# Early products on the normed rows, one turn moved among them, and a last output tile in two column halves

**Profile.** How to read it: one execution, slowest core, us unless ns; L and a number is a source line. 1 busy time by engine, 2 the same in 40 slices (tenths; PEclk the granted TensorE clock), 3 DMA queues, 4 the chain that set the end, 5 groups by cost and what they waited for, 6 DMA issues and landing times.

```text
span 1070.3 us, 14210 instructions
## 1 busy us (share of the span) xinstructions
PE 1052.9 (98%) x5440; PEld 834.2 (78%) x5440; DVE 492.7 (46%) x1035; ACT 456.3 (43%) x785; POOL 399.2 (37%) x300
## 2 busy tenths in 40 slices
PE   8999999999989999999999999999999999999997
PEld 7777776767668876788777888888888888888886
DVE  4754798675771515998588235240000000032434
ACT  6455647676653524323356423352212122233532
POOL 3554630001014342544100154534544444465771
PEclk9999999999999999999999999999999999999999
DMA  9532221111113232233221222223232232323231
GB/s 297 181 97 80 79 79 40 40 41 41 40 55 124 55 113 79 79 90 107 79 79 40 79 79 103 95 79 113 84 109 87 87 109 83 113 78 99 83 114 79
DMA packets 83667, 96.09 MB, mean 90 GB/s; under 512 B 8089, under 2 KB 68722, under 8 KB 83610
## 3 DMA queue, kind: packets, MB, share of 16 engines
q1 hardware_dynamic: 83050, 93.20, 27.4%
q0 software_dynamic: 560, 2.12, 0.6%
HBM read 93.20 MB, written 2.12 MB: 89 GB/s over the span
## 4 chain that ended last, share of the span: by engine, by line
PE 92%; DVE 5%; ACT 2%; issue 1%; POOL 0%; DMA 0%; DVEq 0%; SPq 0%; ACTq 0%
PE bank L1710 54%; PE bank L1994 22%; PE bank L1755 4%; PE bank L1782 3%; PE bank L1823 3%; DVE L L1377 1%; PE bank L1799 1%; PE bank L1975 1%; PE bank L1930 1%; PE bank L1853 1%; DVE L L1427 1%; PE bank L1906 1%; PE bank L1737 0%; DVE w_lo L1592 0%; DVE pool L1382 0%
## 5 line engine op out<-in xcount | busy, mean ns | idle before, releaser
L993 POOL TENSOR_TENSOR w_lo<-raw,w_hi 128x512 fp32r<-128x512 f32 (+1 forms) x190 | 267.0, 1435 | 442.0 <-ACT w_hi L1053 429.7
L1710 PE MATMUL bank<-h_hi,w_hi 128*128 128x512 f32 (+1 forms) x584 | 234.7, 402 | 2.1 <-DVE h_lo L1634 1.6
L1710 PE MATMUL bank<-h_hi,w_lo 128*128 128x512 f32 (+1 forms) x584 | 228.1, 390 | 0.0
L1710 PE MATMUL bank<-h_lo,w_hi 128*128 128x512 f32 (+1 forms) x584 | 227.7, 390 | 0.0
L1053 ACT ACTIVATE w_hi<-raw 128x512 fp32r<-128x512 f32 (+3 forms) x94 | 112.1, 1222 | 119.7 <-PE bank L1710 116.8
L1031 POOL TENSOR_TENSOR w_lo<-raw,w_hi 128x512 fp32r<-128x512 f32 x88 | 110.8, 1290 | 133.9 <-ACT w_hi L1263 67.0
L1994 PE MATMUL bank<-h_hi,w_hi 128*128 128x512 f32 x352 | 137.0, 389 | 0.9 <-DVE h_lo L1634 0.9
L1710 PEld LDWEIGHTS bank<-h_hi,w_hi 128*128 128x128 f32 (+1 forms) x584 | 109.3, 187 | 35.8 <-issue 8.8
L1994 PE MATMUL bank<-h_hi,w_lo 128*128 128x512 f32 x352 | 136.9, 389 | 0.0
L1994 PE MATMUL bank<-h_lo,w_hi 128*128 128x512 f32 x352 | 136.9, 389 | 0.0
L1710 PE MATMUL bank<-w_hi,h_hi 128*128 128x512 f32 x336 | 130.9, 390 | 0.0
(11 more groups left out here) (188 smaller groups left out, 1221.0 us busy)
## 6 DMA issues: line engine op xcount, KB each, us to landing
raw<-in_w_in SPq DMA_DIRECT2D x30, 1024.0 KB, 5.3
raw<-in_w_ffn_gate SPq DMA_DIRECT2D x11, 1024.0 KB, 5.4
raw<-in_w_ffn_up SPq DMA_DIRECT2D x11, 1024.0 KB, 5.4
raw<-in_w_out SPq DMA_DIRECT2D x8, 1024.0 KB, 5.0
raw<-in_w_ffn_down SPq DMA_DIRECT2D x8, 1024.0 KB, 5.0
pool<-in_cmp_w SPq DMA_DIRECT2D x4, 1024.0 KB, 8.7
raw<-in_w_in SPq DMA_DIRECT2D x6, 512.0 KB, 5.4
raw<-in_w_ffn_down SPq DMA_DIRECT2D x4, 768.0 KB, 4.3
```

What stands on the lines that cost most here:

```text
L993: nc.gpsimd.tensor_tensor(w_lo[:, u.n % 2, cols], raw[:, u.n % 2, cols], w_hi[:, u.n % 2, cols].bitcast(F32), ALU.subtract).then_inc(lo_do ...
L1710: ins = mm(bank[t.bank][0:t.m, :], stationary, moving, start=s and p == 0, stop=e and p == 2, skip_group_check=u.token)
```

**Starting point.**

| | before |
|---|---|
| median of three runs | 1072.31 us |
| the profiled execution | 1072.14 us |
| its span | 1070.3 us |
| TensorE busy | 1052.9 us (98%) |
| VectorE, ScalarE, GpSimd busy | 492.7, 456.3, 399.2 us |
| share of the chain that ended last | TensorE 92%, VectorE 5%, ScalarE 2% |

**Task.**

```python
def first_block(x, ...):
    h = rms_norm(x, norm_g)
    dq, dk, dv, dz, nq, nkv, nz, ng = split(h @ w_in)
    o_diff = rms_norm(diff_attention(dq, dk, dv, lam), diff_subln_g) * (1 - lam_init) * silu(dz)
    o_nsa = gated sum of compressed, selected and window attention, * silu(nz)
    return x + concatenate([o_diff, o_nsa]) @ w_out

def second_block(x, ...):
    h = rms_norm_2(x, g_mix)
    c_b, c_c, c_x, q, k, v, iq, ik, iw, g_a, g_b = split(h @ w_in)
    y_a = short_conv_mixer(c_b, c_c, c_x, conv_w) @ w_branch_a
    y_b = dsa_attention(q, k, v, iq, ik, iw, rel_bias) @ w_branch_b
    gates = sigmoid(concatenate([g_a, g_b]) + b_gate)
    x = x + (gates[:D] * y_a + gates[D:] * y_b) @ w_out
    h2 = rms_norm_2(x, g_ffn)
    x = x + (silu(h2 @ w_ffn_gate) * (h2 @ w_ffn_up)) @ w_ffn_down
    return rms_norm_2(x, g_final)
```

**Modification.** The first row tile of x is loaded ahead of the identity and of the first gain. In the three norms, seven feature tiles are turned first, into the seven banks that the first product doesn't need; the eighth is turned after half of the first tile's products, in the bank of the first feature tile. The last row's scaling comes in pieces of 128, 384 and 512 columns. The products of that first tile are reordered by pairs of feature tiles, so that those with h_hi come ahead of those with h_lo. At the end, the last unit's products for the last output tile are made in two halves of 256 columns, the second in a bank of its own; the final gain is multiplied in ahead of the root (gained), and ScalarE scales half of the last two rows. The warm-up before the first turn has 18 products on a zeroed tile in place of 14 on the identity.

```diff
+                    if turned_last[0] is not None:
+                        emit("turn_last", t=turned_last[0])
+                        turned_last[0] = None
                     if end and u.last:
                         evacuated(t)
                         if t.kind == "branch_b" and t.idx < 4:
...
         ts = []
         for k in range(ND):
             t = Tile(0, P, "transpose", k)
-            t.bank, t.waits = banks[k], left[banks[k]]
+            t.bank = banks[k % (ND - 1)]
+            t.waits = left[t.bank]
             t.done = upto("tile_done")
             t.hi = upto("h_hi_done")
             h_hi_at[gain, k] = ("h_hi_done", t.hi)
         emit("transpose_norm", gain=gain, nth=norms_so_far[0], tiles=ts)
         norms_so_far[0] += 1
         fresh[0] = gain
+        turned_last[0] = ts[-1]
     def steps_of(g):
...
-    transposed_norm(R_NORM, (0, 1, COL_BANK, 6, 7, 2, 3, 4))
+    transposed_norm(R_NORM, (1, COL_BANK, 6, 7, 2, 3, 4))
     first_pieces = [0]
...
-        return [b] + [x for x in (4, 5, 6, 7, 0, 1, 2, 3) if x not in (b, last)] + [last]
+        return [x for x in (4, 5, 6, 7, 0, 1, 2, 3) if x not in (b, last)] + [last]
     transposed_norm(R_MIX, banks_after(out1_u[-1].tiles[-1].bank, RING4))
...
-            sp.dma_start(ident, a["const"][:, K_IDENT:K_IDENT + P]).then_inc(first_in, 16)
-            sp.dma_start(vec_rows[R_NORM:R_NORM + ND, :], a["norm_g"][0].rearrange("(r c) -> r c", c=P))\
-              .then_inc(first_in, 16)
             for i in range(NT):
                 sp.dma_start(xres[:, i, :], a["x"][0, P * i:P * i + P, :]).then_inc(x_in[i], 16)
+                if i == 0:
+                    sp.dma_start(ident, a["const"][:, K_IDENT:K_IDENT + P]).then_inc(first_in, 16)
+                    sp.dma_start(vec_rows[R_NORM:R_NORM + ND, :], a["norm_g"][0].rearrange("(r c) -> r c", c=P))\
+                      .then_inc(first_in, 16)
             for u in units_before_ffn:
                 load(u)
                 if u.n == 0:
...
                       .then_inc(raw_in[(n0 + j) % 2], 16)
+            sp.dma_start(gfin, a["g_final_2"].to_broadcast([P, D])).then_inc(gfin_in, 16)
             for u in down_u:
                 load(u)
-            sp.dma_start(gfin, a["g_final_2"].to_broadcast([P, D])).then_inc(gfin_in, 16)
             for i in range(NT - 1):
                 sp.wait_ge(y_done, i + 1)
+                if i == NT - 2:
+                    sp.wait_ge(y_act, 1)
                 sp.dma_start(out[0, P * i:P * i + P, :], zs[:, i, :]).then_inc(out_done, 16)
-            for half in range(2):
-                cols = slice(512 * half, 512 * half + 512)
-                sp.wait_ge(y_done, NT + half)
-                sp.dma_start(out[0, T - P:T, cols], zs[:, NT - 1, cols]).then_inc(out_done, 16)
+            sp.wait_ge(y_done, NT)
+            sp.dma_start(out[0, T - P:T, 512:D], zs[:, NT - 1, 512:D]).then_inc(out_done, 16)
+            sp.wait_ge(y_act, 2)
+            sp.dma_start(out[0, T - P:T, 0:512], zs[:, NT - 1, 0:512]).then_inc(out_done, 16)
             sp.wait_ge(out_done, 16 * (NT + 1))
...
+            def scaled(i):
+                sc.wait_ge(recip_last, i - NT + 3)
+                act_fn(zs[:, i, 0:512], zs[:, i, 0:512], ACT.Copy, scale=st[:, ST_RR + i:ST_RR + i + 1]).then_inc(y_act, 1)
+            def last_rows(half, i, res):
+                x, o = xres[:, i, 512 * half:512 * half + 512], (ST_SS2 if half else ST_SS) + i
+                base, seen = ST_BASE + i, squares_at(3, half, i)
+                if half and i == NT - 1:
+                    sc.wait_ge(last_res, 1)
+                    act_fn(L[:, 6, 0:256], x[:, 0:256], ACT.Square, accum_out=st[:, ST_LAST + 1:ST_LAST + 2])\
+                        .then_inc(squares, 1)
+                    scaled(NT - 2)
+                    x, base, seen = x[:, 256:512], ST_LAST, seen + 1
+                sc.wait_ge(res_done, res)
+                act_fn(L[:, 2 + i, 0:x.shape[1]], x, ACT.Square, accum_out=st[:, o:o + 1]).then_inc(squares, 1)
+                if half:
+                    sc.wait_ge(squares, seen)
+                    sc.wait_ge(base_done, 4 if i == NT - 1 else 3)
+                    act_fn(st[:, ST_RS + i:ST_RS + i + 1], st[:, o:o + 1], ACT.Sqrt, scale=1.0 / D,
+                           bias=st[:, base:base + 1]).then_inc(roots, 1)
+                if half and i == NT - 1:
+                    scaled(i)
             def row(nth, half, i, res):
                 part = slice(0, D) if nth == 0 else slice(512 * half, 512 * half + 512)
...
                     for t in e["tiles"]:
-                        if e["nth"] == 0 and t.idx % 2 == 0:
-                            split_first(PIECE * (t.idx // 2))
+                        if e["nth"] == 0 and t.idx in (0, 4, 6):
+                            for piece in {0: (0, 1), 4: (2,), 6: (3,)}[t.idx]:
+                                split_first(PIECE * piece)
                         sc.wait_ge(tile_done, t.done)
                         act_fn(h_hi[:, t.idx, :], bank[t.bank][:, :], ACT.Copy,
                                scale=col[:, e["gain"] + t.idx:e["gain"] + t.idx + 1]).then_inc(h_hi_done, 1)
...
                     x = xres[:, i, 512 * half:512 * half + 512]
+                    if t is down_u[-1].tiles[-1]:
+                        ve.wait_ge(last_half, 1)
+                        v.tensor_tensor(x, src[:, :], x, ALU.add).then_inc(last_res, 1)
+                        last_row(NT - 2)
+                        ve.wait_ge(tile_done, t.done)
+                        ve.wait_ge(last_res, 1)
+                        v.tensor_tensor(x[:, 256:512], bank[LAST_BANK][:, 256:512], x[:, 256:512], ALU.add)\
+                            .then_inc(res_done, 1)
+                        return
                     ve.wait_ge(tile_done, t.done)
                     if t in merged_tiles:
                         v.scalar_tensor_tensor(x, src[:, :], 0.5, x, ALU.mult, ALU.add).then_inc(res_done, 1)
...
                 chain(v.reciprocal(r, st[:, ST_RS + i:ST_RS + i + 1]))
-                if nth == 3:
-                    ve.wait_ge(gfin_in, 16)
-                for part in [slice(0, D)] if i < NT - 1 else [slice(0, 512), slice(512, D)]:
-                    if nth < 3:
-                        v.tensor_scalar(zs[:, i, part], xres[:, i, part], r, None, ALU.mult).then_inc(xn_done, 1)
-                    else:
-                        v.scalar_tensor_tensor(zs[:, i, part], xres[:, i, part], r, gfin[:, part], ALU.mult, ALU.mult)\
-                            .then_inc(y_done, 1)
-            def row(nth, half, i):
+                for part in [slice(0, D)] if i < NT - 1 else [slice(0, P), slice(P, 512), slice(512, D)]:
+                    v.tensor_scalar(zs[:, i, part], xres[:, i, part], r, None, ALU.mult).then_inc(xn_done, 1)
+            def gained(half, i, res):
+                cols = slice(512 * half, 512 * half + 512)
+                ve.wait_ge(gfin_in, 16)
+                ve.wait_ge(res_done, res)
+                v.tensor_tensor(zs[:, i, cols], xres[:, i, cols], gfin[:, cols], ALU.mult).then_inc(gain_done, 1)
+            def last_row(i):
+                r = st[:, ST_RR + i:ST_RR + i + 1]
+                part = slice(0, D) if i < NT - 2 else slice(512, D)
+                ve.wait_ge(roots, NT * 3 + i + 1)
+                ve.wait_ge(gain_done, NT + i + 1)
+                if i >= NT - 2:
+                    v.reciprocal(r, st[:, ST_RS + i:ST_RS + i + 1]).then_inc(recip_last, 1)
+                    ve.wait_ge(recip_last, i - NT + 3)
+                else:
+                    chain(v.reciprocal(r, st[:, ST_RS + i:ST_RS + i + 1]))
+                v.tensor_scalar(zs[:, i, part], zs[:, i, part], r, None, ALU.mult).then_inc(y_done, 1)
+            def last_rows(half, i, res):
+                if half and i == NT - 1:
+                    ve.wait_ge(squares, squares_at(3, half, i))
+                    v.tensor_scalar(st[:, ST_LAST:ST_LAST + 1], st[:, ST_LAST + 1:ST_LAST + 2], 1.0 / D,
+                                    st[:, ST_BASE + i:ST_BASE + i + 1], ALU.mult, ALU.add).then_inc(base_done, 1)
+                if half and i == 0:
+                    ve.wait_ge(squares, squares_at(3, 0, NT - 1))
+                    v.tensor_scalar(st[:, ST_BASE:ST_BASE + NT], st[:, ST_SS:ST_SS + NT], 1.0 / D, EPS, ALU.mult, ALU.add)\
+                        .then_inc(base_done, 1)
+                gained(half, i, res)
+                if half and i != NT - 2:
+                    last_row(i)
+            def row(nth, half, i, res):
                 if nth == 0:
                     normed_row(nth, i)
+                elif nth == 3:
...
+            def turn_block(t, i):
+                return nc.tensor.transpose(bank[t.bank][:, P * i:P * i + P], zs[:, i, P * t.idx:P * t.idx + P], ident)
+            def turn_last(t):
+                wait_free(pe, t.waits)
+                for i in range(NT):
+                    ins = turn_block(t, i)
```

(108 more changed lines are left out.)

**Estimate beforehand.** TensorE was taken to bound the kernel almost everywhere, so only its idle time and what follows its last product count. Sum: 1072.3 - 0.1 - 1.2 + 0.6 = 1071.6, leaned to 1071.4 us, range 1070.0 to 1072.5.

**Effect.** New time over old: 1.0014, so close to no change.

The changed kernel takes 1074.17 us (median of 22 runs, 1073.27 to 1074.90) against 1072.49 for the kernel before in runs beside it (22 runs, 1072.14 to 1073.26): ratio 1.0014, 95% interval 1.0008 to 1.0020. It is slower: by 0.14% in this ratio, by 1.68 us between the two medians. The profiled execution took 1073.84 us, 1.70 more than that of before.

What follows compares the result with a forecast made beforehand.

Steps and rivals of the forecast that it cites:

- the ending: After the last products: VectorE needs about 2.7 us per row against 2.04 between tiles; last scaled data 0.6 us later.
- the two later turns: At the two later norms: less TensorE idle time around the first product, 0.6 us gained each, 1.2 together.
- The start: Kernel start: first product about a microsecond earlier, mostly lost again in front of the small arrays; 0.1 us gained.
- The path to slower that was named: Halved last tile: 256-column products cost as much as 512-column ones, nine extra of 0.23 us, near 1075; slower 0.05.

**Why the prediction was wrong.**

The prediction was 1071.4 us, within 1070.0 to 1072.5, slightly faster than before; the kernel takes 1074.17, 1.68 more than the kernel before beside it. Below, the last stretch is the time from the start of the down projection to the end, 126.17 us before and 127.93 after.

**The step that failed: the ending was taken to begin at the last four output tiles.** The prediction held that only TensorE's idle time and what follows its last product can move the end. It priced the new products with the final gain only for the second column half and put the four of the first half, some 65 us ahead of the end, at nothing. There they stand between the residual additions on VectorE and make TensorE idle where it was not. Four additions that started 0.60 us apart are spread over 4.8 us, ScalarE's squares wait for them, its split of the next weights starts at 1008.61 instead of 1005.70, GpSimd's and VectorE's low splits follow 2.91 us late, and TensorE loses 1.15 us. This is the main cause of the measured time: the kernel before with nothing but four such products added there took 1074.28 us against 1072.70 beside it, and its last stretch was 1.12 us longer. The changed kernel with these products moved into an idle stretch of VectorE some 17 us later had no gap there, and its last stretch was 1.17 us shorter. The earlier load of the final gain was a rival cause; moved alone in the kernel before, it left that stretch as it was (126.18 against 126.17 us). The gap isn't the whole difference from the forecast: with the four products moved the kernel still took 1073.64 us. The ending is late, as predicted, and the two later turns give 0.8 us less than predicted.

**The ending was sized right: 0.6 us later.** With the gain products of the first half moved, the last stretch is 0.59 longer than before. The mechanism was the one given: VectorE adds, multiplies, waits for the root and scales, 2.67 us per row against 2.04 per tile (2.7 was predicted), and the third addition comes 1.26 us behind the tiles' pace (1.3 was predicted). How 0.6 at the end follows from 1.3 the prediction didn't work out, so that figure is in part luck. With each row scaled one row later, and the final gain left out of the first two row tiles and of half of the third, the additions kept up with the tiles and the last stretch fell to 0.60 under that of before. Scaling one row later, without leaving out any gain, gave 0.21.

**The two later turns were sized three times too large: 0.41 us in all, not 1.2.** The prediction took half of 1.1 us of idle time around the first product (1.0 by the rows) as gained, with the four turns among the products at no extra price. At the second norm (R_FFN) the first product did come 0.98 us earlier. But taking four turns out in front gained next to nothing: 28 turns take 3.81 us where 32 took 3.84, because TensorE now stands 0.35 and 0.19 us for rows that VectorE is still scaling. Put among the products the four turns take 0.36, and gaps between the products, in part waits for ScalarE's high and VectorE's low parts, take another 0.36. That leaves 0.26 us there and 0.15 at the first of the two (R_MIX).

**The start: the small arrays set it, but no gain of 0.1 us is seen.** As predicted, TensorE stands in front of the small arrays until their last transfer has landed, in seven of eight profiles (of these two kernels and six variants of them). In the two profiles compared it went on at 16.73 us before and 17.07 after. Over all eight it was 16.73, 17.12 and 17.65 with the old order of the loads and 16.98 to 18.07 with the new one (at 16.98 it had nothing left to wait for): the ranges overlap, so the sign of the start's effect stays open. That the last transfer lands at the same time isn't shown: it was issued at 13.38 to 14.11 with the old order and at 13.62 to 14.52 with the new one. The first product came forward by 0.24 us (13.38 to 13.14), not by about a microsecond. The first row tile is squared a microsecond earlier (4.10 to 4.30 us instead of 5.14 to 5.35), and then ScalarE waits for the second tile, which it squares at 6.57 to 7.98 instead of 6.52 to 6.73.

**The path to slower that was named wasn't the one.** Products of 256 columns start 0.12 us apart, against 0.23 for 512, so the halved tile costs about 0.1 us and not 2. That the measured time comes near the 1075 named for that path is chance.

In the two profiles the sum is +0.34 for the start, -0.40 from there to the down projection, +1.15 for the gap and +0.61 for the ending: 1.70.

**What to carry to other kernels.**

An engine with 46% of busy time isn't free at every place: before work is put on it, look who waits behind that place, and follow the chain (here VectorE, ScalarE, GpSimd, TensorE) to where the buffers are used, even when the work is meant for something far later. Work that nobody needs yet goes where the engine idles and nobody follows; here the same four products cost 1.15 us in one place and nothing in the other. Taking instructions out gains nothing where the engine then waits for its input instead (28 turns took 3.81 us, 32 took 3.84), and put back where the engine is saturated they cost their time (0.36 us for four).

**What the runs showed of the hardware.**

A VectorE product with both inputs in SBUF took 1.00 us where GpSimd was making w_lo, and 0.69 in the same kernel once GpSimd had stopped (1006.64 us). GpSimd's group of four took 7.54 us instead of 7.11 at that place. In the kernel before, four such products added at the same place show it as well, with 1.07 and 0.69. A longer VectorE instruction weighs more: in the changed kernel GpSimd's third instruction of that group took 3.35 us (from 1000.34) where its first took 1.29 (from 997.84), while VectorE's low split, also with both inputs in SBUF, ran from 999.60 to 1002.53. The Trainium skill, page "SBUF — State Buffer", section "Who interferes with whom", says that a VectorE instruction with two SBUF inputs contends with a GpSimd instruction that reads SBUF. The trace agrees, with 0.31 us for each of the two products that met GpSimd's work, 0.62 of the 2.91 us by which the splits came late.

TensorE's busy time rose by 3.6 us where the time rose by 1.7 and TensorE lost over a microsecond in a gap, while weight loads stayed at 78%. The longer warm-up makes 1.3 us of the rise (7.1 us against 5.8). The Trainium skill, page "Perfetto Trace Analysis", section "Identifying the Most-Contended Engine", calls matmul busy time no good measure of the distance to the roofline, as matmuls are pipelined. The trace agrees: the busy time rose while 1.15 us were lost.
